# Two-layer decoder trunk with top-2-of-8 experts: row numbers for the gather converted and signalled on their own, two blocks before those for the fetch at the end

### What is the reference?

```python
def swiglu(x, w_gate, w_up, w_down):
    return (jax.nn.silu(x @ w_gate) * (x @ w_up)) @ w_down

def moe_swiglu(x, w_router, w_gate, w_up, w_down):
    B, S, D = x.shape                      # 1, 256, 1024
    t = x.reshape(B * S, D)
    logits = (t @ w_router).astype(jnp.float32)
    top_val, top_idx = lax.top_k(logits, TOP_K)          # TOP_K = 2
    top_w = jax.nn.softmax(top_val, axis=-1)
    gates = jnp.sum(jax.nn.one_hot(top_idx, N_EXPERTS, dtype=jnp.float32) * top_w[..., None], axis=1)
    out = jnp.zeros((B * S, D), jnp.float32)
    for e in range(N_EXPERTS):                           # 8 experts, hidden width 3584
        out = out + gates[:, e:e + 1] * swiglu(t, w_gate[e], w_up[e], w_down[e]).astype(jnp.float32)
    return out.astype(x.dtype).reshape(B, S, D)
```

### What was edited?

The two columns for the table are converted as soon as they are there, after block 2 of item 0, and signalled with the first count of `where_s`. The two columns for the fetch are converted where all four were, after block 4, with a second count, for which GpSimd waits ahead of the fetch. GpSimd's wait ahead of the table (`pool.wait_ge(where_s, 1)`, line 498) keeps its value.

```diff
@@ -528,6 +528,7 @@
                 rows_for(j + 1, ids_d[bass.ds((j + 1) * P, P), :])
             store_rows(n_over + (E - 1))
             pool.sem_inc(pool_seen, 1)
+            pool.wait_ge(where_s, 2)
             for c in range(2):
                 for t in range(TT):
                     g.indirect_dma_start(others[c][t], None, y_d,
@@ -1199,7 +1200,7 @@
             def all_rows():
 
                 pick_rows(2)
-                v.tensor_copy(where_u[:, :, :], where_f).then_inc(where_s, 1)
+                v.tensor_copy(where_u[:, 2:4, :], where_f[:, 2:4, :]).then_inc(where_s, 1)
 
             gather_lo(0)
             lo(MOE0 + 2)
@@ -1261,6 +1262,7 @@
                 if first == MOE0:
                     block(2, 0)
                     pick_rows(0)
+                    v.tensor_copy(where_u[:, 0:2, :], where_f[:, 0:2, :]).then_inc(where_s, 1)
                     l_(17)
                     block(3, 6)
                     rows_of_others()
```

### Where does the old version spend its time?

How to read it: one execution, slowest core, us unless ns; L and a number is a source line. 1 busy time by engine, 2 the same in 40 slices (tenths; PEclk the granted TensorE clock), 3 DMA queues, 4 the chain that set the end, 5 groups by cost and what they waited for, 6 DMA issues and landing times.

```text
span 1413.5 us, 19758 instructions
## 1 busy us (share of the span) xinstructions
PE 1384.6 (98%) x7146; PEld 1182.4 (84%) x7146; DVE 1160.2 (82%) x963; ACT 963.1 (68%) x843; POOL 61.8 (4%) x79
## 2 busy tenths in 40 slices
PE   9999999999999998999999999999999999999996
PEld 8998888889988886888888888888888888888885
DVE  5886555568786986988988998898898888888897
ACT  6575444464755775777877777777787777777775
POOL 2001000000000020100000000010000000002000
PEclk9999999999999999999999999999999999999999
DMA  9835655556255999999999999999999999999992
GB/s 260 278 125 198 201 195 178 180 177 184 85 207 210 338 377 324 357 391 382 367 394 383 348 395 391 379 367 395 382 366 394 384 357 382 393 378 371 394 395 118
DMA packets 210231, 437.47 MB, mean 309 GB/s; under 512 B 10792, under 2 KB 58000, under 8 KB 210192
## 3 DMA queue, kind: packets, MB, share of 16 engines
q1 hardware_dynamic: 205776, 423.28, 82.7%
q0 software_dynamic: 4416, 13.65, 2.7%
HBM read 429.03 MB, written 7.87 MB: 309 GB/s over the span
## 4 chain that ended last, share of the span: by engine, by line
PE 80%; issue 11%; DVE 4%; DMA 3%; SPq 1%; ACT 1%; POOL 1%; POOLq 0%; ACTq 0%; DVEq 0%
PE ps L1693 38%; PE ps L1472 25%; PE ps L1436 6%; PE ps L1441 3%; PE ps L1454 2%; PE ps L1404 2%; PE ps L1712 2%; DVE w_lo L836 1%; DMA raw<-in_w_in 1%; DMA row_ids<-token_id,where_u 1%; PE ps L1596 1%; DVE xn L952 1%; DMA arena<-normed_rows,row_of_slot 1%; PE ps L1665 1%; POOL row_ids L502 1%
## 5 line engine op out<-in xcount | busy, mean ns | idle before, releaser
L836 DVE TENSOR_TENSOR w_lo<-raw,w_hi 128x2048 fp32r<-128x2048 f32 x397 | 907.9, 2290 | 128.9 <-ACT w_hi L548 127.5
L548 ACT CAST w_hi<-raw 128x2048 fp32r<-128x2048 f32 x397 | 759.5, 1916 | 185.3 <-PE ps L1693 86.4
L1693 PE MATMUL ps<-w_hi,u_both 128*128 128x512 f32 x1792 | 448.7, 393 | 0.8 <-ACTq L756 0.8
L1693 PEld LDWEIGHTS ps<-w_hi,u_both 128*128 128x128 f32 x1792 | 332.8, 188 | 68.5 <-ACTq L756 1.0
L1472 PE MATMUL ps<-w_hi 128*128 128x512 f32 x1072 | 268.1, 393 | 0.0
L1693 PE MATMUL ps<-w_lo,u_both 128*128 128x512 f32 x896 | 240.2, 390 | 0.0
L1472 PEld LDWEIGHTS ps<-w_hi 128*128 128x128 f32 x1072 | 200.5, 189 | 40.6
L1693 PEld LDWEIGHTS ps<-w_lo,u_both 128*128 128x128 f32 x896 | 168.3, 188 | 35.9
L1472 PE MATMUL ps<-w_lo,w_hi 128*128 128x512 f32 x536 | 143.4, 390 | 0.0
L1472 PEld LDWEIGHTS ps<-w_lo,w_hi 128*128 128x128 f32 x536 | 100.6, 188 | 21.0
L1436 PE MATMUL ps<-u_both,w_hi 128*128 128x512 f32 x352 | 83.8, 390 | 0.6 <-DVE u_both L849 0.6
(11 more groups left out here) (303 smaller groups left out, 927.8 us busy)
## 6 DMA issues: line engine op xcount, KB each, us to landing
raw<-in_moe_w_up SPq DMA_DIRECT2D x112, 1024.0 KB, 7.9
raw<-in_moe_w_down SPq DMA_DIRECT2D x111, 1024.0 KB, 7.0
raw<-in_moe_w_gate SPq DMA_DIRECT2D x110, 1024.0 KB, 7.4
raw<-in_w_in SPq DMA_DIRECT2D x24, 1024.0 KB, 6.5
raw<-in_ffn_w_gate SPq DMA_DIRECT2D x11, 1024.0 KB, 5.5
raw<-in_ffn_w_up SPq DMA_DIRECT2D x11, 1024.0 KB, 5.7
raw<-in_ffn_w_down SPq DMA_DIRECT2D x11, 1024.0 KB, 4.9
raw<-in_w_out SPq DMA_DIRECT2D x8, 1024.0 KB, 5.0
```

The costliest lines, as they stand in the source:

```text
L548: a.copy(w_hi[pair(n)][:, :], raw[raw_of(n)][:, :]).then_inc(hi_done, 1)
L836: v.tensor_tensor(w_lo[pair(n)][:, :], raw[raw_of(n)][:, :], w_hi[pair(n)][:, :].bitcast(F32), ALU.subtract).then_inc(lo_done, 1)
L1693: ins = T.matmul(ps[:, bank, :], u_[xa][:, half * a + k, 0:P], w(wa)[:, k, :], start=(xa, wa, a, k) == (0, 0, 0, 0), stop=(wa, a, k) == (1 ...
```

### What were the times without the change?

| what | before |
|---|---|
| median of 3 runs (lowest, highest) | 1415.88 us (1415.05, 1417.54) |
| profiled execution, its own time | 1415.07 us |
| its span in the trace | 1413.5 us |
| TensorE (PE) busy | 1384.6 us, 98% |
| its weight loads (PEld) busy | 1182.4 us, 84% |
| VectorE (DVE) busy | 1160.2 us, 82% |
| ScalarE (ACT) busy | 963.1 us, 68% |
| GpSimd (POOL) busy | 61.8 us, 4% |
| DMA | 437.47 MB, mean 309 GB/s |
| chain that ended last | PE 80%, issue 11%, DVE 4%, DMA 3%, others 1% or less |

### What was predicted before the run?

TensorE was taken to bound the expert part. Wait 6.86 + transposes 1.10 + matmuls 1.20 = 9.16 us, and 1415.88 - 9.16 gives 1406.7 us; range 1405.0 to 1410.5 us.

### Did it help?

The edit saved 0.63% of the run time.

| | before | changed |
|---|---|---|
| median (lowest, highest), 5 runs each | 1416.63 us (1415.05, 1417.54) | 1408.55 us (1404.82, 1409.01) |
| ratio to before, 95% interval | | 0.9937 [0.9922, 0.9952] |
| again, with 17 runs of before and 6 of the changed kernel | 1417.57 us | 1407.96 us, ratio 0.9935 [0.9921, 0.9950] |
| span of the traced execution | 1413.5 us | 1407.0 us; 1405.8 us in a second trace |

The changed kernel is 0.63% to 0.65% faster by the ratios, some 9 us; the medians differ by 8.1 us in the first comparison and by 9.6 us in the second. The forecast was 1406.7 us and 9.16 us less. The one trace of before is of an execution that took 1415.07 us, 1.6 us under the median of the five, so the spans differ by less than the medians.

A forecast was written before the change was run, and what follows sets the result against it.

The forecast's parts named there:

- 9.16 us less: Forecast gain of the whole change: 6.86 us of wait plus 1.10 and 1.20 us of slow work behind it.
- the one gap in it: End of item 0: the transposes of the rows gathered for item 1 stand still 6.86 us until the gather's DMA lands.
- a chain of some 35 us: From the conversion at 520.51 through table writes, slot read and gather to 555.84; the change starts it earlier, removing nothing.
- That 522 was forecast: Rows for item 1 to land near 522, by the same chain from a new conversion ending near 487.1.
- the 0.17 us that it adds to VectorE: The added conversion takes 0.17 us on an engine that TensorE doesn't wait for here.
- The rows land 27 us before TensorE wants them: Rows land near 522 and TensorE reaches the transposes near 549: 27 us of slack.
- the whole wait of 6.86 us goes: End of item 0: the slack removes all of TensorE's 6.86 us wait ahead of the gathered rows' transposes.
- The low clock behind the gap: Granted clock 0.50 behind the gap: eight transposes 1.97 against 0.87 us, twelve matmuls 3.94 against 2.74; 1.10 and 1.20 go.
- The table's writes may starve TensorE at their new place: Slower case: writes, with transfers at 155 GB/s, meet the weight stream at a worse place, 1419 us; chance of slower 0.02.
- The 12 us that the forecast gave to such waits: If TensorE starves of units, with no gap left for the ring to refill, waits of some 12 us follow, at 1419 us.

### Why was the prediction right?

The main cause: TensorE stood still for 6.86 us at the end of the first expert, for rows whose gather was signalled too late, and the work behind that gap took another 2.30 us more than elsewhere, at a granted clock of 0.50 (1.2 GHz). The early signal took both away. The same piece of TensorE's work, from the end of the matmuls ahead of the transposes to the end of the twelve behind them, takes 12.77 us in the trace before, 3.61 and 3.62 us in two traces of the changed kernel. In the larger comparison the kernel is 0.65% faster, ratio 0.9935 [0.9921, 0.9950], or 9.2 us of 1417.6. The first median, 1408.55 us, lies 1.9 us above the forecast of 1406.7; 0.75 us of that is the median of before, 1416.63 us over five runs and 1415.88 over the three that the forecast started from, and the rest is within the interval.

1. *TensorE bounds the expert part, and the one gap in it is at the end of the first expert.* Held, but for 0.85 us of idle time ahead of the first expert's products, which is there before and after alike. From the end of the piece above to the end of the last product TensorE took 837.89 us in before, 838.55 and 837.92 us in the changed kernel's traces, and so a gap closed there comes out of the time whole, less 0.66 us in one of them.

2. *The signal starts a chain of some 35 us, which the change moves and doesn't shorten.* Held: conversion at 488.8 us, rows landed at 522.6 us, 34 us later. That 522 was forecast is in part luck, as the conversion ended 1.9 us later than forecast and the chain behind it was 1.6 us shorter than in before; in the second trace it took 36 us, from 488.2 to 524.2. Nothing hung on it. With both conversions kept in their new form but GpSimd made to wait for the second count, the kernel took 1417.0 us, ratio 0.9995 [0.9983, 1.0007], and the wait was 7.6 us. So neither the split of the conversion nor the 0.17 us that it adds to VectorE matters. With the signal 18.9 us later than before, the kernel took 1431.31 us beside 1416.65, and the wait 22.3 us.

3. *The rows land 27 us before TensorE wants them, so the whole wait of 6.86 us goes.* Held, with 28 us, and 26 us in the second trace. The gain isn't in proportion to the head start: with the signal one block (16.8 us) ahead of the old one and not two, the ratio was 0.9946 [0.9930, 0.9963], and half the gain (0.9969) is ruled out. The length of the wait was read from a single execution. In three other traces with the signal at its old place the rows landed 6.5, 7.6 and 9.0 us behind TensorE's last work ahead of them, so that the forecast's 9.16 us meets the measured 9.2 us as closely as this is luck; the interval of the ratio holds 7.1 to 11.2 us.

4. *The low clock behind the gap costs 1.10 and 1.20 us more.* Held. The eight transposes went from 1.97 to 0.87 us and the next twelve matmuls from 3.94 to 2.74 us. Filling the gap with useless matmuls, the rows landing no sooner, left the matmuls behind it at 0.87 and 2.78 us; a fill of 12.06 us made the kernel only 2.8 us slower (ratio 1.0018 [1.0008, 1.0027]; for a gap of 6.86 us it would be 1.0037 without a gain of clock). With a fill of some 6 us it was faster than with none, ratio 0.9983 [0.9974, 0.9993], or 1 to 3.7 us, though in the one execution of it that was traced the rows were 2.84 us later than the fill's end and the clock fell all the same. The Trainium skill, TensorE: Matmul & The Clock Gate, section "What's actually happening", says that the array's clock is gated by how busy it has been of late; the granted clock of 0.50 behind the gap and of 1.00 behind the fill agrees.

5. *The table's writes may starve TensorE at their new place.* This was the strongest case against, and it didn't come about. The transfers fell to 198 and 164 GB/s in two stretches of 5 us, and TensorE was busy for all of both. The 12 us that the forecast gave to such waits come from no row, and no run shows them. Something of the kind is seen elsewhere, below 1 us: 0.66 us lost to a late weight unit near 1302 us in one of two traces, and a wait of 0.9 us near 555 us where the table was written one block later than in the changed kernel. Neither repeats enough to be priced.

### What carries over to other kernels?

A wait in a stage that is otherwise bound by one engine is worth its length, plus what that engine's next instructions take beyond the same instructions elsewhere; compare the durations behind the wait with those of a later round before you sum. When several values are converted and signalled together, look which one the longest chain needs, and signal that one when it is ready. Only the head start that covers the wait pays (here some 7 us of the 33 by which the rows landed sooner), so count the slack, leave room for the chain's spread (33.8 to 37.7 us in seven traces here) and stop there.

### What did the runs show of the hardware?

The gather's time depends on the load. From issue to landing the first one took 7.3 us in before and 7.1 to 8.7 us in the others with weights in flight, and 4.5 us where the signal came a block late and TensorE's stillness had stopped the weight stream. All other gathers of the eight traces took 7.1 to 9.7 us. The Trainium skill, DMA: Bandwidth & Descriptors, section "Latency and other measured facts", states that a lighter load on device memory makes a transfer's fixed cost smaller; the 4.5 us against 7.3 agrees in direction.

Short gaps cost clock in some executions and not in others. At the normed tokens' transposes TensorE's idle time differed between eight traces from 0.67 to 2.36 us. Behind gaps of 1.88, 1.96 and 2.36 us the twelve filling matmuls took 2.55, 2.36 and 2.77 us, with a granted clock of 0.57, 0.50 and 0.50 from 426 to 429 us; behind one of 2.11 us, and all the shorter ones, they took 1.50 us, with a clock of 1.00. That is over 1 us of spread between executions of the same code, and the traces of two kernels can differ by it for no reason of the change.
